# Spreading memory's norm rows by TensorE, one down wait per half, and later places for the query convolutions and two pooled products

### What does this kernel compute?

```python
x <- LN1(alpha*x + 1/2 * (silu(x @ w_gate) * (x @ w_up)) @ w_down)

# mixer
qkv, z, a, b, p, gate_dn, gate_pool = split(x @ w_in)
qkv = silu(causal_depthwise_conv4(qkv));  q, k, v = split(qkv)     # q needed late, k and v early
a_low = strict_lower((beta*k) k^T * decay)                          # per chunk and head
u, w = solve(a_low + I, [v*beta, k*beta*exp(gc)])
# the scan over chunks: v_new = u - w S;  o = (q exp(gc)) S + attn v_new;  S = S exp(g_last) + k_dec^T v_new
y_pool = (pool_mix(p) @ pool_w * pool_scale) @ w_pool_branch
merged = sigmoid(gate_dn) * y_dn + sigmoid(gate_pool) * y_pool

# cross-attention
m = (mem - mean) * rsqrt(var + eps) * mem_ln_g + mem_ln_b           # 256 x 1024
k, v = m @ xa_wk, m @ xa_wv
```

### Which lines change?

Four edits. (1) Gamma and beta of the memory norm are loaded as one row each, ahead of the memory tokens, and four matmuls with a row of ones spread them into PSUM banks 0 to 3, where VectorE reads them. (2) The last down product waits for the low part of its second half only when it comes to that half. (3) The query projections get PSUM copies of their own (`RAWQ`); both first inverses go ahead of convolution 8, and convolution 9 is cut into its taps, one in each of levels 0 to 3 of the first pair; values no longer wait for the queries. (4) `gate3` is spread over 13 points instead of 11, and `pool_out0` starts at point 52 instead of 50, so that two of its four products and all of `pool_out1` stand behind the scan; GpSimd takes the root of the own norm before both of its pool gates.

```diff
-KEYS_OUT, ALL_OUT = 2 + 4, 2 + len(PROJECT)
+KEYS_OUT, VALUES_OUT, ALL_OUT = 2 + 4, 2 + 8, 2 + len(PROJECT)
-        "pool_map": (38, 39), "gate3": (39, 50), "pool_out0": (50, 53), "pool_out1": (53, 54)}
+        "pool_map": (38, 39), "gate3": (39, 52), "pool_out0": (52, 54), "pool_out1": (53, 54)}
+        MEMG, MEMB = at("MEMG", [1, D], F32, "LNG"), at("MEMB", [1, D], F32, "LNB")
+        ONES = at("ONES", [1, P], F32, "SIG")
+        RAWQ = at("RAWQ", [P, 2, 2, TAIL + P], F32, "GUl", 2 * 2048)
...
-            for t, (dst, row, loaded) in enumerate(((LNG, a["mem_ln_g"], gamma_in), (LNB, a["mem_ln_b"], beta_in))):
+            sp.dma_start(MEMG[:, :], a["mem_ln_g"]).then_inc(gamma_in, 16)
+            sp.dma_start(MEMB[:, :], a["mem_ln_b"]).then_inc(beta_in, 16)
+            for t in range(MT):
                 sp.dma_start(MEMX[:, t, :], mem_v[:, t, :]).then_inc(mem_in[t], 16)
-                sp.dma_start(dst[:, :], row.broadcast_to([P, D])).then_inc(loaded, 16)
...
# TensorE, down_and_norm
-                pe.wait_ge(w_lo, down_pos(j, 1, 1) + 1)
...
                         for n in range(2):
+                            if i == 0:
+                                pe.wait_ge(w_lo, down_pos(j, n, 1) + 1)
...
+            pe.wait_ge(sem("exponent"), 1)
+            for row, loaded, bank in ((MEMG, gamma_in, 0), (MEMB, beta_in, 2)):
+                pe.wait_ge(loaded, 16)
+                for n in range(2):
+                    last = mm(PS[:, bank + n, :], ONES[0:1, :], row[0:1, n * 512:(n + 1) * 512], start=True, stop=True)
+                last.then_inc(sem("row_spread"), 1)
             pe.wait_ge(mask_in, 16)
-            spin(0, 6)
+            spin(7, 6)
...
                 elif kind == "values":
-                    pe.wait_ge(conv_out, ALL_OUT)
+                    pe.wait_ge(conv_out, VALUES_OUT)
...
                 elif kind == "own_products":
+                    pe.wait_ge(conv_out, ALL_OUT)
...
# ScalarE
-            for w in range(6, len(PROJECT) - 1):
+            for w in (6, 7):
                 conv_in_out(w)
                 for e in FIRST_EVENTS[w]:
                     event(*e)
-            conv_in(len(PROJECT) - 1)
+            for w in (8, 9):
+                conv_in(w)
             first_inverses(0)
-            conv_to_place(len(PROJECT) - 1)
+            conv_to_place(8)
             for p in range(NT // 2):
+                if p == 1:
+                    act.wait_ge(conv_out, ALL_OUT)
...
+                    if (p, lv) == (0, 4):
+                        conv_to_place(9)
...
# GpSimd
-            pool_gated(0)
             pool.wait_ge(sem("own_var"), 1)
             inverse_root(RNO[:, :], SSO[:, 1, :]).then_inc(sem("own_rstd"), 1)
-            pool_gated(1)
+            for n in range(2):
+                pool_gated(n)
...
# VectorE, stats
+                    dve.wait_ge(sem("row_spread"), 1)
+                    gamma = PS[:, 0:2, :].rearrange("p b n -> p (b n)")
...
# VectorE, end of memory's norm
-            dve.wait_ge(beta_in, 16)
+            dve.wait_ge(sem("row_spread"), 2)
...
-                v.scalar_tensor_tensor(MEMX[:, t, :], MEMX[:, t, :], RSTD[:, t:t + 1], LNB[:, :], ALU.mult, ALU.add)\
+                v.scalar_tensor_tensor(MEMX[:, t, :], MEMX[:, t, :], RSTD[:, t:t + 1],
+                                       PS[:, 2:4, :].rearrange("p b n -> p (b n)"), ALU.mult, ALU.add)\
...
# VectorE, convolutions
-            def conv(w):
+            def conv(w, taps=range(CONV_K)):
...
-            for w in range(6, len(PROJECT)):
-                if w == len(PROJECT) - 1:
-                    for t in range(2):
-                        first_inverse(t)
+            for w in (6, 7):
                 conv(w)
                 for e in FIRST_EVENTS[w]:
                     event(*e)
+            for t in range(2):
+                first_inverse(t)
+            conv(8)
             v.memset(ST[:, :, :], 0.0).then_inc(sem("state"), 1)
...
+                    if p == 0 and lv < CONV_K:
+                        conv(9, [lv])
```

More of the change, by code:

```diff
@@ L302, in build @@
         at("PAR", [P, 2, 2, HALF], F32)
-        LNG = at("LNG", [P, D], F32)
-        LNB = at("LNB", [P, D], F32)
+        at("LNG", [P, D], F32)
+        at("LNB", [P, D], F32)
         MASK = at("MASK", [P, N_MASKS, P], F32)
@@ L1407, in conv_in @@
                     split_gu(S_QKV + n + 2, n % 2)
-                act.wait_ge(conv_done, w + 1)
                 banks = PS[:, 2 * (w % 2):2 * (w % 2) + 2, :]
                 if h is not None:
+                    act.wait_ge(conv_done, w + 1)
                     op(RAW[:, :, HALO + h * HALF:HALO + (h + 1) * HALF], banks, ACT.Copy).then_inc(unit_read, 1)
                 else:
-                    op(RAW[:, :, HALO + OWN * P - TAIL:HALO + SEQ], banks[:, :, 0:TAIL + P], ACT.Copy).then_inc(unit_read, 1)
+                    op(RAWQ[:, w % 2, :, :], banks[:, :, 0:TAIL + P], ACT.Copy).then_inc(unit_read, 1)
             def conv_to_place(w):
@@ L1822, in stats @@
                 v.tensor_scalar(VE[:, t:t + 1], MV[:, t, 1:2], LN_EPS, None, ALU.add).then_inc(ln_var, 1)
[L1823 to L1826, removed]
+                if x is X:
+                    if t == 0:
+                        dve.wait_ge(gamma_in, 16 * (LN_ORDER[name] + 1))
+                    gamma = LN1G[:, :]
+                else:
+                    dve.wait_ge(sem("row_spread"), 1)
+                    gamma = PS[:, 0:2, :].rearrange("p b n -> p (b n)")
+                v.scalar_tensor_tensor(x[:, t, :], x[:, t, :], MV[:, t, 0:1], gamma, ALU.subtract, ALU.mult)\
                     .then_inc(ln_scaled, 1)
@@ L1950, in _ @@
             v.memset(L2EPS[:, :], L2_EPS)
+            v.memset(ONES[:, :], 1.0)
             v.memset(NEGHALF[:, :], -0.5).then_inc(sem("exponent"), 1)
@@ L2027, in conv @@
                 first, width = (h * HALF, HALF) if h is not None else (OWN * P, P)
-                for k in range(CONV_K):
+                for k in taps:
                     if k:
@@ L2032, in conv @@
                         start = HALO - CONV_K + 1 + k + first
-                        src = RAW[:, c, start:start + width]
+                        if h is None:
+                            src = RAWQ[:, w % 2, c, TAIL - CONV_K + 1 + k:TAIL - CONV_K + 1 + k + P]
+                        else:
+                            src = RAW[:, c, start:start + width]
                         chunk = SLOT_COL[n] // P + c
@@ L2042, in conv @@
                             ins.then_inc(tap, 1)
-                ins.then_inc(conv_done, 1)
+                if CONV_K - 1 in taps:
+                    ins.then_inc(conv_done, 1)
             conv(0)
```

### What did one profiled run look like?

How to read it: one execution, slowest core, us unless ns; L and a number is a source line. 1 busy time by engine, 2 the same in 40 slices (tenths; PEclk the granted TensorE clock), 3 DMA queues, 4 the chain that set the end, 5 groups by cost and what they waited for, 6 DMA issues and landing times.

```text
span 1273.8 us, 16174 instructions; the slowest of 8 cores (1261.1 to 1273.8 us)
## 1 busy us (share of the span) xinstructions
PE 1229.5 (97%) x6476; PEld 1032.0 (81%) x6476; DVE 758.0 (60%) x1179; ACT 436.7 (34%) x743; POOL 178.5 (14%) x178
## 2 busy tenths in 40 slices
PE   6899999999999999999999989999999999999996
PEld 6888888888888888888888778788898888588885
DVE  5465656666565756565656596567334443346987
ACT  3453231313232222223231333335333421135764
POOL 1330010101010101010010174213202200100000
PEclk9899999999999999999999999999899999999999
DMA  7732021212121211212021401122612310799993
GB/s 217 248 117 83 28 74 33 67 40 77 34 67 34 66 45 55 66 34 75 26 82 34 120 13 56 34 66 61 213 67 74 124 63 7 251 308 308 306 302 126
DMA packets 91371, 130.59 MB, mean 103 GB/s; under 512 B 4896, under 2 KB 65952, under 8 KB 91168
## 3 DMA queue, kind: packets, MB, share of 16 engines
q1 hardware_dynamic: 89632, 127.45, 32.4%
q10 hardware_dynamic: 1664, 2.10, 0.5%
HBM read 126.91 MB, written 2.62 MB: 102 GB/s over the span
## 4 chain that ended last, share of the span: by engine, by line
PE 87%; DVE 7%; DMA 3%; ACT 1%; issue 1%; POOL 0%; SPq 0%; DVEq 0%; ACTq 0%
PE PS L778 11%; PE PS L781 11%; PE PS L780 11%; PE PS L703 8%; PE PS L704 8%; PE PS L705 8%; PE PS L1009 3%; PE PS L1075 3%; PE PS L1063 3%; PE PS L939 3%; PE PS L934 2%; PE PS L1184 2%; PE PS L1186 2%; PE PS L1185 2%; PE PS L793 1%; PE PS L1152 1%
## 5 line engine op out<-in xcount | busy, mean ns | idle before, releaser
L778 PE MATMUL PS<-XBh,UH 128*128 128x512 f32 x616 | 240.1, 390 | 1.1 <-DVE UL L1874 1.1
L781 PE MATMUL PS<-XBh,UL 128*128 128x512 f32 x616 | 239.7, 389 | 0.0
L780 PE MATMUL PS<-XBl,UH 128*128 128x512 f32 x616 | 239.7, 389 | 0.0
L703 PE MATMUL PS<-UH,HH 128*128 128x512 f32 x352 | 138.3, 393 | 6.0 <-DVE X L1854 3.2
L1641 POOL TENSOR_TENSOR HL<-HF,HH 128x512 fp32r<-128x512 f32 x44 | 57.1, 1298 | 592.8 <-ACT HH L1336 592.8
L704 PE MATMUL PS<-UL,HH 128*128 128x512 f32 x352 | 137.7, 391 | 0.0
L705 PE MATMUL PS<-UH,HL 128*128 128x512 f32 x352 | 137.5, 391 | 0.0
L778 PEld LDWEIGHTS PS<-XBh,UH 128*128 128x128 f32 x616 | 115.6, 188 | 26.0 <-DVE UL L1874 2.2
L781 PEld LDWEIGHTS PS<-XBh,UL 128*128 128x128 f32 x616 | 115.6, 188 | 24.0
L780 PEld LDWEIGHTS PS<-XBl,UH 128*128 128x128 f32 x616 | 115.6, 188 | 23.8
L1887 DVE TENSOR_TENSOR X<-X,PS 128x512 f32<-128x512 f32 x144 | 97.2, 685 | 50.3 <-PE PS L705 48.4
(11 more groups left out here) (289 smaller groups left out, 2213.4 us busy)
## 6 DMA issues: line engine op xcount, KB each, us to landing
RING<-in_w_in SPq DMA_DIRECT2D x6, 2048.0 KB, 14.4
GR<-in_ffn_w_gate SPq DMA_DIRECT2D x22, 512.0 KB, 3.8
GR<-in_ffn_w_up SPq DMA_DIRECT2D x22, 512.0 KB, 3.7
UF<-in_ffn_w_down SPq DMA_DIRECT2D x44, 256.0 KB, 2.8
RING<-in_ffn_w_gate SPq DMA_DIRECT2D x11, 1024.0 KB, 14.8
RING<-in_ffn_w_up SPq DMA_DIRECT2D x11, 1024.0 KB, 16.7
RING<-in_ffn_w_down SPq DMA_DIRECT2D x5, 2048.0 KB, 16.2
KW<-in_xa_wk SPq DMA_DIRECT2D x4, 1024.0 KB, 9.9
```

What stands on the lines that cost most here:

```text
L703: mm(out, lh, rh, start=(i == 0), stop=False)
L778: mm(out, UH[u][:, k, :], XBh[operand][:, k, :], start=(opens and k == 0), stop=False, skip_group_check=True)
L780: mm(out, UH[u][:, k, :], XBl[operand][:, k, :], start=False, stop=False, skip_group_check=True)
L781: last = mm(out, UL[u][:, k, :], XBh[operand][:, k, :], start=False, stop=(k == 3), skip_group_check=True)
```

### How fast was the old version?

| what | value |
|---|---|
| time, median of 2 runs | 1287.84 us (1286.34 to 1289.34) |
| profiled execution, own time | 1275.74 us |
| its span on the slowest core | 1273.8 us (cores 1261.1 to 1273.8) |
| PE / DVE / ACT / POOL busy | 97% / 60% / 34% / 14% |
| chain that ended last | PE 87%, DVE 7%, DMA 3% |
| stretch 727:730 us | PE busy 0.18 of 3.00, PEclk 1.00 |
| stretch 730:735 us | PE busy 5.00 of 5.00, PEclk 0.66 |
| stretch 750:760 us | PE 8.67, DVE 10.00, POOL 10.00 of 10.00, PEclk 1.00 |
| stretch 884:892 us | PE busy 6.05 of 8.00, PEclk 0.74 |
| stretches 892:896, 896:900, 900:904 us | PE 4.00 of 4.00 each, PEclk 0.50, 0.73, 1.00 |
| stretch 1036:1080 us | PE busy 43.61 of 44.00, PEclk 1.00 |

### What happened to the run time?

Change in run time: -0.57%.

The changed kernel took 1280.11 us (median of 43 runs), the kernel before 1288.39 us beside it (42 runs). The ratio is 0.9943, 95% interval 0.9922 to 0.9963, which is 4.8 to 10.0 us, 7.3 us by its middle; the medians themselves lie 8.3 us apart. The forecast was 1281.8 us.

The account below looks back on a forecast made before the run. TensorE, 97% busy, was taken to bound the kernel nearly everywhere; start 1.0, down product 1.1, inverses 2.1 and clock 1.8 summed to 6.0 us off, giving 1281.8 us, range 1277 to 1287.

Parts of the forecast that it names:

- The waits for T: First inverses: without convolution 8 ahead, TensorE's waits of 1.37 and 0.67 us go; level 0 begins 2.1 us earlier.
- The clock: At 884 to 900 us: if the clock holds once gaps ahead close, about 3 us; 6 in 10, so 1.8.
- The start: Memory tokens' norm: VectorE's 1.25 us wait for the second tile shrinks; the keys' first product comes 1.0 us earlier.
- The down product: Last down product: the first half waits only for GpSimd's low part, done at 728.8, not until 729.99; 1.1 us off.
- The forecast's way to a slower end: Clock falls in last scan steps, pooled products at half clock delay ON, VectorE swallows the down gain; about 1290 us.
- The pool: Around the scan's end: about 0.9 us leaves the last pair, two more products stand behind; these cancel within 1 us.

### Why was the prediction right, and which of its sizes were off?

The forecast was 6.0 us off, to 1281.8 us; the ratio of the measured times is 0.9943, so 7.3 us off (4.8 to 10.0), to a median of 1280.1 us. The forecast said that TensorE bounds the kernel and that each of the four edits is worth what it takes off a wait of TensorE. That held, with something on top: two of those waits had also cost clock behind them. The stages of the two profiles, as means of the eight cores, give 8.4 us up to the product with the branch weights: 2.2 at the start, 1.2 at the down product, 2.5 ahead of the inverses, 3.4 in the levels (2.9 of them the clock), nothing in the scan, and 0.9 given back behind it. So every gain was forecast somewhat too small, 6.0 us against 8.4 by the stages; that the whole time, with 7.3 us, came closer is not the forecast's merit.

**The main cause** is VectorE's new order at the first inverses: it makes both start tiles `T`, for which TensorE waits, before query convolution 8 instead of after it. It acts in two parts, below. "Undisturbed" are the cores without the stretch of 150 to 160 us at a granted clock of 0.81. With the edit of the query convolutions alone the undisturbed cores ended 5.3 us earlier (4.1 to 6.5). When in the changed kernel only convolution 8 was put ahead of the first inverses again, they ended 4.4 us later than the changed kernel's (3.7 to 5.8, two sessions compared), of 7.2 that they had gained.

- *The waits for T.* Two waits of TensorE, 1.37 and 0.67 us, were forecast to go, 2.1 us in all. The stage ahead of level 0 went from a median of 153.7 to 151.4 us, so 2.3. With convolution 8 put back it took 153.7 to 154.0 us. Right in mechanism and size.
- *The clock.* The forecast took 6 in 10 that the clock holds once the gap is closed, with 3 us if so, hence 1.8 us. It held. The levels took 187.4 to 187.7 us on five of eight cores before, with a granted clock of 0.50 for about 10 us behind the gap, 182.9 on the other three, and 182.4 on all eight after. So the fall costs 4.5 to 4.8 us where it comes, and 2.9 us on the mean of the eight cores. The 3 us were not worked out: the three windows that the forecast named (8 us at 0.74, 4 at 0.50, 4 at 0.73) are 5.2 us short of full clock. That 3 is near the mean is luck, as the forecast did not know that only some cores fall. That the gap makes the clock fall is shown by filling it: with seven short dummy products in it and the ends of the waits left as they were, the levels took 182.9 us on all four undisturbed cores and the undisturbed span fell by 1.9 us (0.9 to 3.1). With the gap restored in the changed kernel by convolution 8 they took 185.3 to 187.1 us on all six. Over all profiles the clock fell there on 13 of 18 undisturbed cores with the gap open, and on none of 38 with it closed or filled. The two levels are 0.50 and 1.00 of full speed, 1.2 and 2.4 GHz. The Trainium skill, "TensorE: Matmul & The Clock Gate", under "What's actually happening", says that this is no boost but a gate that activity releases; by that rule, filling a gap is as good as closing it as far as the clock goes, and the run with the gap filled agrees.

**The start** was the term that was sized worst: 1.0 us was forecast, and the first product of the keys came 2.2 us earlier by the mean of the cores (20.7 to 18.5) and 2.9 by the median (20.95 to 18.05). The step that was short took only VectorE's wait of 1.25 us for the second tile of tokens. Two more waits behind the same loads were left out. VectorE had also waited for gamma, 0.74 us on that core and 1.2 on the mean of all; both waits gone, the first normalised tile was ready at 12.5 us instead of 13.9 (means). And the identity stood in the same queue: TensorE's twelve products of it began at 12.19 us, so that the first transposes began at 14.92 us although the first normalised tile was ready at 14.2. After the change they began at 12.81 us on the slowest core, right behind the tile. Putting the two old loads of gamma and beta back into the queue, with TensorE's spread of the rows kept, brought the first product to 21.6 us (median): the queue is what was bought, the spread only makes it possible. The gain reached the first FFN product: 85.3 to 83.1 us, means of cores that differ by up to 8 us among themselves; over the other profiles, those with the loads put back left out, that mean was 85.9 and 86.4 us with the old start and 82.5 to 83.9 with the new one. With the start's edit alone, the undisturbed span fell by 1.8 us (0.9 to 3.5).

**The down product**: 1.1 us was forecast, by TensorE waiting only for GpSimd's low part of the first half; the stage shrank by 1.2 us (mean 5.0 to 3.8). The forecast read the wait of 2.82 us on the slowest core; the other seven waited 1.4 to 1.8 us. Afterwards five cores wait 0.15 us at most and three 1.0 to 1.4, and on those the last down weights landed late. What the forecast left out is the clock: behind the wait of 2.82 us it stood at 0.50 for 3.4 us, and the last down product's first 36 instructions took 10.1 us instead of 8.5. Over all profiles it fell so on 8 of 32 cores with the old order of waits and on 1 of 40 with the new one, each time behind a wait of 2.2 to 3.1 us. The edit was not run by itself. The forecast's way to a slower end had VectorE, busy all through LN1, swallow this gain; it did not, for the stage behind it lost its 2.3 us in full.

**The pool**: moving two pooled products (four instructions) behind the scan was forecast to gain and cost the same within 1 us. The levels gained 0.6 us rather than 0.9, and 0.9 us were lost behind the scan (7.6 to 8.5 us from the own output O to the branch product): four more instructions of 0.43 us each are 1.7 us, of which a wait of 0.59 hid a part, and ON, the normalised output, was turned 1.1 us after it was ready. With the old places restored the undisturbed span was 1260.2 us against 1261.3; this edit brought nothing. The forecast's way to a slower end had the clock fall there and the pooled products run at half of it; it was at 1.00.

**What stays open**: the whole time of the queries' edit alone did not show its gain (1289.39 us against 1288.71 before), although its undisturbed cores did. In it the cores with the long stretch at clock 0.81 ended 22.6 us behind the undisturbed ones (medians 1285.8 and 1263.2), where it was 15.3 us in the kernel before and 14.7 in the changed kernel. In its profile that stretch lay over the projections and the inverses, in that of the changed kernel over the last 150 us. Why it begins where it does, what sets its cost, and whether the change moves it, was not tried. So the undisturbed cores speak for the causes above. For the slowest core's time, only the fall by all four edits together is measured; how it splits among them is not shown.

### What carries over to other kernels?

Read behind a short gap on TensorE, not only in it: here 2.0 us of waiting cost 4.5 to 4.8 more in the clock behind it, which shows as a busy engine with half as many instructions per microsecond, and on some cores only, so look at all of them. Work of VectorE that nobody awaits goes behind the work that TensorE awaits; if it can't, a few dummy matmuls in the gap buy back the clock. A load that copies one row to many partitions is paid by every load behind it in the queue, so list who waits for it and what stands behind it (here gamma itself, the next tile and the identity) before pricing it. And price a stage by the same measure on both sides, mean or median over all cores: the slowest core of one profile and that of the next had different waits.

### What did the runs show of the hardware?

The same copies of one row cost little to 128 partitions and a great deal to 127. With two loads to 128 partitions in the queue the identity's first product began at 13.63 us, with two to 127 partitions at 49.16 us, and from 16 to 20 us the 16 DMA engines together were busy for 0.06 of the time, about the share of one, and moved 27 GB/s. The Trainium skill, "DMA: Bandwidth & Descriptors", under "Why a DMA increments its semaphore by 16 and not by 1", says that the number of engines is the largest up to 16 that divides the outer sizes, so that 127 partitions go to a single engine; the trace agrees with that.

The clock fell behind waits of only 1.4 and 0.7 us with 0.7 us of transposes between them. It fell on five of eight cores in one execution of the kernel before, on two of four undisturbed ones with the start's edit alone, and on six of six with convolution 8 put back; the same waits do not always bring it. Where it lasted about 10 us the levels took 4.4 to 4.8 us longer, where it lasted 7 us (three cores) 2.9 to 3.2 us.
